# Low-rank gate products of a bidirectional gated-attention block: both directions in separate rows of the PE array

## What was changed

Before, `lrT` has 32 partitions: 16 forward and 16 backward channels. Both gate weights are padded with zeros to 32 rows, so both gate products read partitions 0 to 31. After, the 32 low-rank columns of the weights are laid side by side twice, so the low-rank product has 64 output partitions (channels 0 to 31 twice), and the forward weights lie in partitions 0 to 31 and the backward weights in partitions 32 to 63. The forward product reads rows 0 to 31, the backward one rows 32 to 63. The wait for bank 1 is moved ahead of the forward product.

```diff
-    w_lr_d = nc.dram_tensor("w_lr", [128, KC * 32], ...)
+    w_lr_d = nc.dram_tensor("w_lr", [128, KC * 64], ...)
...
-        wg = sb("wg", [32, 2, 512], BF16, side="right")
-        lrT = sb("lrT", [32, S], BF16, side="right")
-        wlr = sb("wlr", [128, KC, 32], BF16, side="right")
+        wg = sb("wg", [64, 512], BF16, side="right")
+        lrT = sb("lrT", [64, S], BF16, side="right")
+        wlr = sb("wlr", [128, KC, 64], BF16, side="right")
...
-                        ins = e.matmul(ps[0:32, b, :], lhsT=wlr[:, k, :], rhs=hT[:, g, k, :], start=(k == 0), stop=(k == KC - 1))
+                        ins = e.matmul(ps[0:64, b, :], lhsT=wlr[:, k, :], rhs=hT[:, g, k, :], start=(k == 0), stop=(k == KC - 1))
...
-                        b = before(("gkf", r))
-                        e.matmul(ps[:, b, :], lhsT=wg[:, 0, hc], rhs=lrT[:, tok], start=True, stop=True).then_inc(full_s[b], 1)
-                        b = before(("gkb", r))
-                        e.matmul(ps[:, b, :], lhsT=wg[:, 1, hc], rhs=lrT[:, tok], start=True, stop=True).then_inc(full_s[b], 1)
+
+                        bf = before(("gkf", r))
+                        bb = before(("gkb", r))
+                        e.matmul(ps[:, bf, :], lhsT=wg[0:32, hc], rhs=lrT[0:32, tok], start=True, stop=True).then_inc(full_s[bf], 1)
+                        e.matmul(ps[:, bb, :], lhsT=wg[32:64, hc], rhs=lrT[32:64, tok], start=True, stop=True).then_inc(full_s[bb], 1)
...
-                    e.activation(out=lrT[:, g * 512:(g + 1) * 512], in_=ps[0:32, 6, :], func=AF.Copy).then_inc(free_s[6], 1)
+                    e.activation(out=lrT[:, g * 512:(g + 1) * 512], in_=ps[0:64, 6, :], func=AF.Copy).then_inc(free_s[6], 1)
...
-                e.dma_start(out=wg[0:16, 0, :], in_=w_gk_f_d).then_inc(s_wg, 16)
-                e.dma_start(out=wg[16:32, 1, :], in_=w_gk_b_d).then_inc(s_wg, 16)
+                e.dma_start(out=wg[0:16, :], in_=w_gk_f_d).then_inc(s_wg, 16)
+                e.dma_start(out=wg[48:64, :], in_=w_gk_b_d).then_inc(s_wg, 16)
```

More of the change, by code:

```diff
@@ L35, in build @@
     w_hd_d = nc.dram_tensor("w_hd", [NH, 128, KC * 768], F32, kind="ExternalInput").ap()
-    w_lr_d = nc.dram_tensor("w_lr", [128, KC * 32], F32, kind="ExternalInput").ap()
+    w_lr_d = nc.dram_tensor("w_lr", [128, KC * 64], F32, kind="ExternalInput").ap()
     w_gk_f_d = nc.dram_tensor("w_gk_f", [16, 512], F32, kind="ExternalInput").ap()
@@ L1272 @@
         "w_hd": f(w_hd.transpose(0, 2, 1, 3)).reshape(NH, 128, -1),
-        "w_lr": f(blk(OLR, 32).transpose(1, 0, 2)).reshape(128, -1),
+        "w_lr": f(np.concatenate([blk(OLR, 32), blk(OLR, 32)], axis=2).transpose(1, 0, 2)).reshape(128, -1),
         "w_gk_f": f(w_gk_f)[0], "w_gk_b": f(w_gk_b)[0], "w_out": f(w_out)[0], "final_g": f(final_g),
```

## The program it belongs to

```python
(q, k, v, z_a, lr_f, lr_b, b_gate, c_gate, h_c, z_c) = jnp.split(proj, idx, axis=-1)
g_f = jax.nn.log_sigmoid(jnp.einsum('bsr,re->bse', lr_f, w_gk_f) + b_gk_f) / 16.0   # lr_f: 16 wide
g_b = jax.nn.log_sigmoid(jnp.einsum('bsr,re->bse', lr_b, w_gk_b) + b_gk_b) / 16.0
...
o_fwd = gla_direction(q, k, v, g_f, strict=False)
o_bwd = flip(gla_direction(flip(q), flip(k), flip(v), flip(g_b), strict=True))
```

## Baseline

| | us |
|---|---|
| median of 3 runs | 1288.45 |
| lowest run | 1287.84 |
| profiled execution, its own time | 1282.62 |
| its span (slowest core) | 1281.1 |
| spans of the 8 cores | 1271.3 to 1281.1 |
| PE busy | 1187.3 (93%) |
| DVE busy | 776.6 (61%) |
| ACT busy | 696.0 (54%) |
| POOL busy | 416.1 (32%) |

### Profiler output for the unedited kernel

The page is one execution under the profiler, slowest core; times in us unless marked ns, Lnnn a source line. Parts: engine busy times, 40 slices in busy tenths (PEclk is TensorE's granted clock), DMA queues, the critical chain, the costliest instruction groups (busy, mean ns, idle before and its releaser), DMA issues.

```text
span 1281.1 us, 23398 instructions; the slowest of 8 cores (1271.3 to 1281.1 us)
## 1 busy us (share of the span) xinstructions
PE 1187.3 (93%) x6384; PEld 577.5 (45%) x6384; DVE 776.6 (61%) x1313; ACT 696.0 (54%) x1553; POOL 416.1 (32%) x630
## 2 busy tenths in 40 slices
PE   1997999999999999999999999999999898889996
PEld 1453444444545444454544445444444344444442
DVE  2574766675656767666676776655776464353332
ACT  4775737774545677554557765556677343331211
POOL 2031342234545323355432334545232322120000
PEclk9998999999999999999999999999999899989998
DMA  9245304003231101332410105144344335656652
GB/s 218 82 128 145 116 21 104 34 34 77 68 92 51 46 34 51 61 88 65 98 36 34 50 18 120 67 152 157 67 111 145 107 116 206 200 212 205 215 202 93
DMA packets 57326, 132.18 MB, mean 103 GB/s; under 512 B 4944, under 2 KB 33776, under 8 KB 55408
## 3 DMA queue, kind: packets, MB, share of 16 engines
q1 hardware_dynamic: 49600, 97.04, 22.8%
q0 software_dynamic: 7600, 33.66, 11.0%
HBM read 101.41 MB, written 46.14 MB: 115 GB/s over the span
## 4 chain that ended last, share of the span: by engine, by line
PE 79%; DMA 7%; DVE 4%; issue 4%; ACT 3%; POOL 1%; SPq 1%; DVEq 0%; ACTq 0%; POOLq 0%
PE ps L287 29%; PE ps L358 17%; PE ps L492 15%; PE ps L344 4%; PE ps L338 4%; DMA xt<-x 3%; DMA x<-x 2%; DMA r<-w_out 1%; PE ps L299 1%; PE ps L391 1%; DVE t L717 1%; PE ps L401 1%; PE ps L458 1%; PE ps L443 1%; PE ps L453 1%
## 5 line engine op out<-in xcount | busy, mean ns | idle before, releaser
L287 PE MATMUL ps<-hT,wc 128*128 128x512 bf16 x2048 | 467.3, 382 | 3.7 <-DVE T L826 3.7
L287 PEld LDWEIGHTS ps<-hT,wc 128*128 128x128 bf16 x2048 | 199.0, 98 | 225.2 <-issue 14.5
L358 PE MATMUL ps<-whd,hT 128*128 128x512 bf16 x1024 | 232.7, 381 | 3.0 <-DVE t2r L800 3.0
L492 PE MATMUL ps<-wo,yt 128*128 128x512 bf16 x896 | 210.4, 388 | 0.0
L1024 POOL TENSOR_TENSOR yc<-t,sgz 128x512 bf16<-128x512 f32 x64 | 84.8, 1325 | 240.5 <-DVE t L720 236.5
L1060 POOL TENSOR_SCALAR sf<-T,Dall 128x256 bf16<-128x256 f32 x124 | 114.3, 922 | 128.0 <-DVE T L852 126.9
L358 PEld LDWEIGHTS ps<-whd,hT 128*128 128x128 bf16 x1024 | 98.0, 98 | 119.7 <-issue 13.0
L1052 POOL TENSOR_SCALAR sbs<-T,Dall 128x256 bf16<-128x256 f32 x124 | 113.0, 922 | 77.1 <-DVE T L826 75.0
L492 PEld LDWEIGHTS ps<-wo,yt 128*128 128x128 bf16 x896 | 88.3, 100 | 104.1 <-issue 9.0
L705 DVE TENSOR_TENSOR sgz<-ps,sgz 128x512 f32<-128x512 f32 x64 | 44.3, 692 | 142.2 <-ACT sgz L551 142.2
L926 DVE TENSOR_TENSOR r<-ps,x 128x512 f32<-128x512 f32 x64 | 44.0, 690 | 136.1 <-PE ps L492 95.5
(11 more groups left out here) (105 smaller groups left out, 1812.5 us busy)
## 6 DMA issues: line engine op xcount, KB each, us to landing
xt<-x SPq DMA_DIRECT2D x32, 512.0 KB, 5.7
x<-x SPq DMA_DIRECT2D x32, 512.0 KB, 5.8
out<-r POOLq DMA_DIRECT2D x32, 512.0 KB, 3.3
t_scratch<-t2r SPq DMA_DIRECT2D x24, 512.0 KB, 2.6
t2r<-t_scratch SPq DMA_DIRECT2D x24, 512.0 KB, 3.8
wc<-w_cv POOLq DMA_DIRECT2D x8, 1024.0 KB, 9.8
yT_scratch<-yc SPq DMA_DIRECT2D x64, 128.0 KB, 2.0
yt<-yT_scratch SPq DMA_DIRECT2D x16, 512.0 KB, 6.4
```

The lines of the kernel that those rows point to most:

```text
L287: ins = e.matmul(ps[:, b, :], lhsT=wc[c % 2][:, part, k, :], rhs=hT[:, g, k, :], start=(k == 0), stop=(k == KC - 1))
L358: ins = e.matmul(ps[:, b + j, :], lhsT=hT[:, group_of(r), k, tt * 128:(tt + 1) * 128], rhs=whd[:, k, 256:768], start=(k == 0), stop=(k == ...
L492: ins = e.matmul(ps[:, b, :], lhsT=lhsT, rhs=wo[:, wo_at(c), half * 512:(half + 1) * 512], start=(c == 8), stop=(c == 7))
```

## On the chip

Slower: a run takes 0.92% more time than it did.

| | before | after |
|---|---|---|
| median of 6 runs, us | 1288.14 | 1300.23 |
| ratio, 95% interval | | 1.0092 (1.0058 to 1.0126) |
| profiled execution, its own time, us | 1282.62 | 1302.2 |
| span of the slowest core, us | 1281.1 | 1300.6 |
| granted clock, mean of 8 cores | 0.9835 | 0.9798 |

The change made the kernel slower by 0.9%, inside 2%, but clearly. In the kernel after the lines from the gate products on stand one further down: the forward product is L331, the backward one L332, the value products L359.

The account below looks back on a forecast made before the run. The prediction took PE (TensorE) to set the pace in the four projection stages. From 1288.45 us it took 6 us for the overlapping gate pairs and added 1 us, giving 1283 us, range 1278 to 1290 us.

Parts of the forecast that it names:

- long before: Gate pair: the forward product now also waits for bank 1, which the order of work frees long before; no cost given.
- PE sets the pace: Four projection stages: PE busy 100.50 of 104.00 us in the first head's, so time saved there should mostly reach the end.
- some of the gain may come back as waits of TensorE for VectorE: Part of the saving may return as PE waiting for DVE, 3.0 us at the value products already; no size given.
- 0.18 to 0.20 was estimated: 32 gate pairs: streaming both products at once saves 0.18 to 0.20 us a pair, 6 us in all; 7.7 us if fully.
- The wider low-rank product: Low-rank product: same 64 x 512 columns streamed with twice the weight columns; 0.13 MB more weights at the start, below 1 us.
- The strongest case against the forecast: Gate pair does not overlap, stays at 0.54 us or more; wider weights and longer load cost 2 to 3 us: 1291 us.

## Looking back

### Why the prediction was wrong

The forecast was 1283 us, a gain of 5; measured were 1300 us, a ratio of 1.0092 (1.0058 to 1.0126), and in a second set of runs 1.0085 (1.007 to 1.0101). The cause of the loss has two parts of about the same size, and the gain that was forecast did not come even with both of them out of the way.

**The main cause: the wait for bank 1, moved ahead of the forward gate product.** The forecast put this wait at nothing: bank 1 is freed "long before" by the order of work. It is freed by VectorE's merge of the previous group's scores, and in the kernel before that merge ended at 212.32 us, 0.09 us after the forward product had started and 0.15 us before the backward one did. With both waits ahead of the pair, the forward product waits for the merge as well, and it begins the group's chain: softplus on ScalarE, scans on VectorE, and on to the next merge. Merge to forward product 0.15 us, to softplus 0.52, to scan 2.58 and to the end of the next merge 9.41 make 12.66 us: the step, from one group's forward product to the next, grew to that from 12.41. With this wait moved and nothing else changed, the kernel before took 12.66 us a step and 0.41% more time (0.25 to 0.57); with the waits put back into their old order, the changed kernel had its 12.41 us back. Over four heads the stages from first to last gate pair grew from 347.34 to 352.17 us, 4.8 us: about 0.25 us in five of the seven steps of each stage, while the first two together hardly grew, or got shorter.

**The second cause: the clock, at the start of a head.** The forecast did not think of it. There the pair streams at once, TensorE is through 0.2 us sooner and then waits for VectorE, whose time does not move. It is idle for 2.1 to 2.3 us instead of 1.9 to 2.1. Behind this wait the granted clock fell to the lower level, 1.2 GHz, at 10 of the 16 starts of heads 1 and 2 (counted from 0) on the eight cores, where it was 2 of 16 before, and such a drop made the 32 products behind it last up to 8.75 us instead of 7.07. With the backward product of the changed kernel held back until the forward one was done at the starts of heads alone, 4 of 32 pairs, there were no drops there, and the ratio fell from 1.0085 (1.007 to 1.0101) to 1.0042 (1.0027 to 1.0056): the pair at the head's start costs (1.0085 - 1.0042) x 1287, some 5.5 us, and what is left is what the moved wait costs alone. The Trainium skill's page "TensorE: Matmul & The Clock Gate", in its section "Terms", puts the penalty at the throttled time times the share of the clock that is gone. An estimate by this rule, from the row with a mean granted clock of 0.89 over 15.6 us, is (1 - 0.89) x 15.6 = 1.7 us, and the trace agrees with 1.68.

**The step "PE sets the pace", by which time saved on it should mostly reach the end, failed.** TensorE was busy for 100.5 of 104 us of the stage, and the forecast read the pace from that and from ScalarE waiting for the gate product. But the step was a loop through three engines: forward gate product, softplus, scans and key copies on VectorE, state products, key and value products, next forward product, 12.41 us in all. The backward product is not on that loop. With the backward product in another bank, so that the pair waited for nothing, the pair took 0.32 us of TensorE with separate rows and 0.53 without, and the step was 12.41 us with both, the ratio 1.0002 (0.9991 to 1.0012) and 0.9991 (0.9975 to 1.0007). The 0.2 us went into a longer wait for the key copies, 2.01 instead of 1.80 us from the query to the state products. ScalarE's wait for the gate product was that loop seen from ScalarE, not a sign that TensorE was late by itself. The forecast did say that some of the gain may come back as waits of TensorE for VectorE, but it gave this no price, and here it took the whole gain. From the state products to the next forward product the loop is TensorE's own work, 2.40 + 3.55 us; whether time saved there would shorten the step was not tried.

**What held.** The two products do stream at once: both start at 207.55 us, and the pair costs 0.32 instead of 0.54 us, a saving of 0.22 where 0.18 to 0.20 was estimated. The Trainium skill's page "TensorEngine Tiling (Array Packing)" states under "Key Properties" that different tiles can load weights and multiply in parallel, and the trace agrees. The wider low-rank product cost nothing (444 ns a product beside 442). The strongest case against the forecast, that the products would not overlap, did not occur.

**Open.** The drops at heads 1 and 2 do not make up the 5.5 us alone: a core had two of them at most, 3.4 us. More drops stand further back too, in the convolution stage of head 2 (15 over eight cores in both profiles of the changed kernel, 5 before, 9 to 10 in each of the others). Over the whole span the mean granted clock of the eight cores was 0.980 in the second profile of the changed kernel and 0.983 with the pair in turn at the heads' starts; an estimate of the time that goes with it is (0.98325 - 0.98000) x 1287 = 4.2 us. So what the pair at the heads' starts costs is shown as a sum, by holding it back, and not drop by drop. Not every wait of 2.1 to 2.3 us is followed by a drop (5 or 6 of 16 are not); why one is and the next is not was not tried. And the parts taken singly add up to less than the whole: the moved wait alone costs 0.41%, and with the waits back in their old order 0.24% is left (0.11 to 0.36), 0.65% beside 0.85 to 0.92%. The intervals leave open whether the two causes add to each other.

### What to carry to other kernels

Before a wait is moved ahead of another instruction, look up in the trace when what it waits for really ends: a wait that shows no idle time can be at its limit, and here 0.15 us behind the merge was the sign. A busy engine is not yet the one that sets the pace: follow one period of the loop from an instruction to its next turn and see whether what is to be saved lies on it. Where TensorE ends early ahead of a wait whose end stays, look at the granted clock behind the wait: here 0.2 us more of idle time went with drops of 1.68 us each, so the time saved there was worse than nothing.

### What the runs showed of the hardware

Two products with 32 rows each, in different row groups and different banks, started within 0.01 us of each other and cost 0.32 us together; in the same rows, where nothing held the second back, they started 0.21 to 0.24 us apart and cost 0.52 to 0.54 us. Among the starts of heads 1 and 2 over eight profiles, the clock fell to 1.2 GHz behind 2 of 8 waits of 2.04 to 2.08 us in the kernel before and 32 of 48 of 2.08 to 2.29 us where the pair streams at once ahead of the wait, and behind none of the 72 others, whose idle stretches were at most 1.93 us long or lay in two parts of at most 1.3 us with work between them. The starts of head 3, over the same profiles, agree: a drop behind 22 of 22 waits of 2.33 to 2.83 us, 10 of 22 of 2.00 to 2.23 us, and none of the 20 others, of at most 1.92 us or in two parts of at most 1.4 us.
